# A streaming encoder layer on 8 cores: homes of the early loads, the engine that updates the prompt's thresholds, where |w| is applied, and the costs of the planner

**Profile.** How to read it: one execution, slowest core, us unless ns; L and a number is a source line. 1 busy time by engine, 2 the same in 40 slices (tenths; PEclk the granted TensorE clock), 3 DMA queues, 4 the chain that set the end, 5 groups by cost and what they waited for, 6 DMA issues and landing times.

```text
span 1300.0 us, 27715 instructions; the slowest of 8 cores (1293.0 to 1300.0 us)
## 1 busy us (share of the span) xinstructions
PE 992.8 (76%) x7908; PEld 534.3 (41%) x7908; DVE 910.8 (70%) x2196; ACT 963.1 (74%) x1704; POOL 326.9 (25%) x766
## 2 busy tenths in 40 slices
PE   2667600999989877896897888889888888777785
PEld 2423200777755434453444443434344434333332
DVE  5377877334346777877888888888888888786531
ACT  2455666655546576796996989898989998996873
POOL 4584020545311233222222222221221111110100
PEclk9756655999989888998998999999999999998998
DMA  8685000977411201101101010101010101000000
GB/s 250 199 258 144 9 0 5 269 206 193 127 62 46 79 10 57 47 15 54 58 2 57 2 58 14 44 23 36 1 57 4 55 2 57 2 17 2 17 1 17
DMA packets 62867, 83.09 MB, mean 64 GB/s; under 512 B 19328, under 2 KB 39552, under 8 KB 62720
## 3 DMA queue, kind: packets, MB, share of 16 engines
q1 hardware_dynamic: 62720, 81.33, 20.8%
HBM read 68.15 MB, written 13.09 MB: 62 GB/s over the span
## 4 chain that ended last, share of the span: by engine, by line
PE 52%; ACT 16%; issue 14%; DVE 10%; DMA 4%; POOL 2%; SPq 1%; DVEq 0%; ACTq 0%; POOLq 0%
PE psx L864 8%; ACT sb_mb L1760 6%; ACT sb_P L1768 5%; PE psx L957 4%; PE psx L1060 4%; PE psx L1062 4%; PE psx L1109 4%; PE psx L1116 3%; PE psx L1050 3%; PE psx L978 3%; PE psx L1051 3%; DVE sb_sc L1414 2%; PE psx L1087 2%; ACT sb_rr L1746 2%; DVE sb_mb L1478 1%
## 5 line engine op out<-in xcount | busy, mean ns | idle before, releaser
L1768 ACT ACTIVATE sb_P<-psx 128x512 bf16<-128x512 f32 x676 | 418.3, 625 | 116.6 <-PE psx L1036 56.6
L1478 DVE TENSOR_SCALAR_CACHE_REDUCE sb_mb<-sb_sc,sb_bis 128x1664 bf16<-128x1664 f32 (+13 forms) x159 | 243.5, 1532 | 77.6 <-POOL sb_bis L1896 75.3
L1746 ACT ACTIVATE sb_rr<-psx,sb_wabs 128x512 f32<-128x512 f32 (+4 forms) x376 | 252.5, 679 | 37.4 <-DVE sb_sc L1414 16.8
L1414 DVE SCALAR_TENSOR_TENSOR sb_sc<-sb_rr,sb_wsgn,sb_sc 128x512 f32<-128x512 f32 (+4 forms) x329 | 229.7, 698 | 28.9 <-ACT sb_rr L1746 14.7
L1760 ACT ACTIVATE sb_mb<-sb_sc,sb_bis 128x2464 bf16<-128x2464 f32 (+14 forms) x145 | 212.7, 1467 | 37.4 <-DVE sb_bis L1497 34.7
L864 PE MATMUL psx<-sb_w_in_b,sb_hT 128*128 128x512 bf16 (+2 forms) x800 | 187.4, 382 | 16.8 <-DVE sb_sga L1316 3.6
L1109 PE MATMUL psx<-sb_KA_ckv,sb_P 128*128 128x129 bf16 x1088 | 106.1, 222 | 43.7 <-ACT sb_P L1768 40.4
L978 PE MATMUL psx<-sb_KT,sb_qiT 128*128 128x512 bf16 (+3 forms) x304 | 109.7, 363 | 20.0 <-ACT sb_rr L1746 14.8
L1109 PEld LDWEIGHTS psx<-sb_KA_ckv,sb_P 128*128 128x128 bf16 x1088 | 74.3, 98 | 117.0 <-issue 96.1
L864 PEld LDWEIGHTS psx<-sb_w_in_b,sb_hT 128*128 128x128 bf16 x800 | 78.4, 103 | 102.2 <-issue 40.1
L1060 PE MATMUL psx<-sb_qbT,sb_KT 128*128 128x512 bf16 x272 | 108.4, 399 | 9.5 <-DVE sb_mb L1507 5.4
(11 more groups left out here) (236 smaller groups left out, 1862.0 us busy)
## 6 DMA issues: line engine op xcount, KB each, us to landing
sb_xb<-xp SPq DMA_DIRECT2D x32, 512.0 KB, 4.1
y_p<-sb_xb SPq DMA_DIRECT2D x16, 512.0 KB, 2.6
sb_cf<-c_ckv SPq DMA_DIRECT2D x24, 256.0 KB, 3.7
sb_cf<-c_k SPq DMA_DIRECT2D x24, 256.0 KB, 4.2
sb_cf<-c_v SPq DMA_DIRECT2D x24, 256.0 KB, 4.6
sb_cf<-c_kidx SPq DMA_DIRECT2D x18, 128.0 KB, 7.5
sb_cf<-w_out SPq DMA_DIRECT2D x4, 512.0 KB, 7.0
sb_xb<-w_out SPq DMA_DIRECT2D x4, 512.0 KB, 7.7
```

The costliest lines, as they stand in the source:

```text
L1414: e.scalar_tensor_tensor(out=dst, in0=rr[no % NRR][:, 0:n], scalar=wsgn[:, h:h + 1], in1=dst, op0=ALU.mult, op1=ALU.add).then_inc(sig("dve ...
L1478: e.tensor_scalar(out=t["mb"][:, 0:nd], in0=t["sc"][:, 0:nd], scalar1=bis[:, 0:1], scalar2=None, op0=ALU.is_ge, op1=ALU.add, accum_out=bis ...
L1746: e.activation(out=rr[no % NRR][:, 0:n], in_=w_bank("dot", key)[:, 0:n], func=AF.Relu, scale=wabs[:, h:h + 1]).then_inc(sig("act_idx", "rr ...
L1768: e.activation(out=Pt[no % 3][0:f["nk"], :], in_=bank(no % 2)[0:f["nk"], :], func=AF.Exp).then_inc(sig("act_att", "P", no), 1)
```

**Old kernel.**

| what | value |
|---|---|
| time, median of 3 | 1303.47 us (1303.44 to 1334.02) |
| profiled execution, its own time | 1301.56 us |
| span of its slowest core | 1300.0 us (the cores 1293.0 to 1300.0) |
| TensorE busy (matmul) | 992.8 us, 76% |
| ScalarE busy | 963.1 us, 74% |
| VectorE busy | 910.8 us, 70% |
| GpSimd busy | 326.9 us, 25% |
| chain that ended last | PE 52%, ACT 16%, issue 14%, DVE 10%, DMA 4% |

**Task.**

```python
def project(x, pos, ...):                     # x (b, t, 1024), w_in (1024, 2792)
    z = rmsnorm(x, norm_g) @ w_in             # columns: c_q 256, c_kv 128, k_pe 32, gate_a 512, q_b 512, k_b 128,
    ...                                       #          v_b 128, q_idx 512, k_idx 64, w_idx 8, gate_b 512
    w_idx = w_idx * (IDX_HEADS ** -0.5)

def dsa_attend(k, v, k_idx, pos_k, rel_bias, n_top, q, q_idx, w_idx, pos_q):      # n_top = 256
    dots = einsum('bthd,bsd->bths', q_idx, k_idx) * (IDX_DIM ** -0.5)
    score = einsum('bths,bth->bts', relu(dots), w_idx)
    score = where(chunk_admissible(pos_q, pos_k), score, -inf)
    _, sel = top_k(score, n_top)
    ...                                       # attention with bias over the selected keys, 8 heads, 2 KV heads

# beside it latent attention (mla_attend) over all admissible keys, 8 heads, 128+32 key columns;
# both outputs are gated, concatenated, multiplied by w_out (1024 x 1024), added to x, and normalised
```

**Change tried.**

1. Staging slots: the first eight pieces of `w_in` get eight slots, so that none of them waits. For that the transposed `w_uq` (`uqT`) moves from `sc` to `KA_ckv` and `KA_v`, and the ones columns in these are set later.
2. The loads of `w_out` are issued behind piece 23 of `w_in` and the index keys of chunk 5, cache load 0 behind the last `w_out` piece.
3. In the prompt's bisection GpSimd does all updates, also those behind VectorE's counts.
4. |w| is multiplied into the index queries as they leave PSUM (one VectorE multiply in the place of a ScalarE copy); the ReLUs carry no scale.
5. The planner's durations and its TensorE rate (2100 to 2390 columns per us) are changed, and with them the order of the instructions.

```diff
-PE_RATE = 2100.0
+PE_RATE = 2390.0
...
     def updater(it, i):
-        return "POOL" if counters(it, i) == ("ACT",) else "DVE"
+        return "DVE" if i == S else "POOL"
...
         if k == "R":
-            return {"ACT": 0.14 + width(s_[1:]) / 1100.0}
+            return {"ACT": 0.05 + width(s_[1:]) / 1200.0}
         if k == "A":
-            return {"DVE": 0.22 + width(s_[1:]) / 960.0}
+            return {"DVE": (0.13 if s_[3] else -0.1) + width(s_[1:]) / 960.0 if width(s_[1:]) > 256 else 0.4}
...
-                    "ACT": 0.57}
+                    "ACT": 0.48}
         if k == "pv":
-            return {"PE": (516 if s_[2] == "m" else 400) / PE_RATE}
+            return {"PE": 0.222 if s_[2] == "m" else 0.12}
...
-    W_SLOT = [0, 1, 2, 3, 4, 5, 0, 1, 5, 0, 1, 6, 7, 5, 0, 1, 6, 7, 5, 0, 1, 5, 0, 1]
+    W_SLOT = [0, 1, 2, 3, 4, 5, 6, 7, 0, 1, 5, 6, 7, 0, 1, 5, 6, 7, 0, 1, 5, 0, 1, 5]
...
         if k == "wout":
-            return ([("POOL", ("wout", m - 2))] if m >= 2 else [("DVE", ("wuv",))] if m == 1 else []) if en == "SP" else [("SP", s_)]
+            if en == "POOL":
+                return [("SP", s_)]
+            return [("POOL", ("wout", m - 2))] if m >= 2 else [("SP", ("ldw", 23)), ("SP", ("kidx", 5, 1))] + ([("DVE", ("wuv",))] if m == 1 else [])
...
-            return {1: [("DVE", ("bias", 1))], 2: [("POOL", ("kidx", 7, 3))]}.get(s_[1], [])
+            return {0: [("SP", ("wout", 7))], 1: [("DVE", ("bias", 1))], 2: [("POOL", ("kidx", 7, 3))]}.get(s_[1], [])
...
-    uqT = sc[0:64, 2048:4096].rearrange("p (h j) -> p h j", h=8)
+    uqT = [ka[0:64, 0:2048].bitcast(F32).rearrange("p (h j) -> p h j", h=4) for ka in (KA_ckv_t, KA_v_t)]
...
+        elif name == "g4":
+            ve.wait_ge(*at("ps_g4", i))
+            ve.wait_ge(*at("wabs", i))
...
+            e.tensor_tensor(out=qi_bt[:].rearrange("p (h d) -> p h d", h=8), in0=w_bank("g4", i).rearrange("p (h d) -> p h d", h=8),
+                            in1=wabs[:].unsqueeze(2).to_broadcast([128, 8, 64]), op=ALU.mult).then_inc(sig("dve_proj", "qi_bt", i), 1)
...
-            e.activation(out=qi_bt[:], in_=w_bank("g4", i), func=AF.Copy).then_inc(sig("act_proj", "qi_bt", i), 1)
...
-        e.activation(out=rr[no % NRR][:, 0:n], in_=w_bank("dot", key)[:, 0:n], func=AF.Relu, scale=wabs[:, h:h + 1]).then_inc(sig("act_idx", "rr", key), 1)
+        e.activation(out=rr[no % NRR][:, 0:n], in_=w_bank("dot", key)[:, 0:n], func=AF.Relu).then_inc(sig("act_idx", "rr", key), 1)
...
+        if counters(it, i) == ("ACT",):
+            ...
+        else:
+            po.wait_ge(*at("c", i, it))
+            e.tensor_scalar(out=bis[:, 7:8], in0=bis[:, 1:2], scalar1=TOPK - 0.5, scalar2=wid[:, 0, it:it + 1], op0=ALU.is_ge,
+                            op1=ALU.mult).then_inc(sig("pool_bis", "d", i, it), 1)
...
-        for k in range(6):
+        for k in range(8):
             sp_ldw(sp, k)
         for n in range(4):
             sp_kif(sp, n)
-        for k in range(6, 8):
-            sp_ldw(sp, k)
```

More of the change, by code:

```diff
@@ L125, in build_once @@
     KT = sb("KT", [128, 16, 4, 128], BF16)
-    KA_ckv = sb("KA_ckv", [128, 16, 129], BF16)
-    KA_v = sb("KA_v", [128, 16, 2, 65], BF16)
+    KA_ckv_t = sb("KA_ckv", [128, 2064], BF16)
+    KA_v_t = sb("KA_v", [128, 2080], BF16)
+    KA_ckv = KA_ckv_t[:].rearrange("p (k d) -> p k d", k=16)
+    KA_v = KA_v_t[:].rearrange("p (k g d) -> p k g d", k=16, g=2)
     nkT = sb("nkT", [128, 4, 128], BF16)
@@ L282, in build_once @@
     READ = {"hT": ("ACT", "hT", "hT"), "g0": ("DVE", "g0c", "kpe_f"), "g1": ("DVE", "g1b", "sga"), "g2": ("ACT", "g2", "qb_bt"),
-            "g3": ("ACT", "g3", "kv_f"), "g4": ("ACT", "g4", "qi_bt"), "g5": ("DVE", "g5b", "sgb"), "kT": ("DVE", "kT", "KT"),
+            "g3": ("ACT", "g3", "kv_f"), "g4": ("DVE", "g4", "qi_bt"), "g5": ("DVE", "g5b", "sgb"), "kT": ("DVE", "kT", "KT"),
             "qpe": ("DVE", "qpe", "qpe_b"), "qp": ("DVE", "qp", "qpeT"), "qb": ("ACT", "qb", "qbT"), "qi": ("DVE", "qi", "qiT"),
@@ L308, in parts @@
             name, i = s_[1:]
[L309 to L315, removed]
+            e = {"x0": {"ACT": 1.04}, "x1": {"DVE": 0.15, "POOL": 0.65}, "x2": {"DVE": 0.66}, "hT": {"ACT": 0.9}, "g0a": {"ACT": 0.62},
+                 "g0b": {"DVE": 0.25, "POOL": 0.65}, "g0c": {"DVE": 2.1, "POOL": 0.6, "SP": 0.2}, "g1a": {"ACT": 0.48}, "g1b": {"DVE": 0.6},
+                 "g5a": {"ACT": 0.48}, "g5b": {"DVE": 0.6}, "g2": {"ACT": 0.48}, "g3": {"ACT": 0.75, "POOL": 0.9, "SP": 0.3},
+                 "g4": {"DVE": 0.65}, "kT": {"DVE": 0.7}, "ql0": {"ACT": 0.48}, "ql1": {"DVE": 0.6}, "qpe": {"DVE": 2.1},
+                 "qp": {"DVE": 0.6}, "qb": {"ACT": 1.17}, "qi": {"DVE": 0.88}, "oT": {"ACT": 0.9}, "uv": {"DVE": 0.6}, "mT": {"ACT": 0.9},
+                 "y0": {"DVE": 0.6}, "y1": {"DVE": 0.6}, "ya": {"ACT": 1.04}, "yb": {"DVE": 0.15, "POOL": 0.65}, "yc": {"DVE": 1.2, "SP": 0.1},
+                 "sob": {"DVE": 0.6}}[name]
             if name == "g3" and has_idx(i):
@@ L330, in parts @@
                 return {"DVE": 0.3 + nd / 960.0, "ACT": 0.45 + m / 1200.0}
-            return {"ACT": 0.4 + n / 1200.0} if counters(*s_[1:]) == ("ACT",) else {"DVE": 0.2 + n / 960.0}
+            return {"ACT": 0.28 + n / 1200.0} if counters(*s_[1:]) == ("ACT",) else {"DVE": 0.13 + n / 957.0}
         if k == "mask":
@@ L337, in parts @@
             return {"PE": 512.0 * ((2 if u[1] == "m" else 1) + (1 if f["mask"] else 0) + (1 if f["bias"] is not None else 0)) / PE_RATE,
-                    "ACT": 0.57}
+                    "ACT": 0.48}
         if k == "pv":
-            return {"PE": (516 if s_[2] == "m" else 400) / PE_RATE}
+            return {"PE": 0.222 if s_[2] == "m" else 0.12}
         if k == "bu":
-            return {"DVE": 0.9 if s_[2] == S else 0.65} if updater(*s_[1:]) == "DVE" else {"POOL": 0.9}
+            return {"DVE": 0.93 if s_[2] == S else 0.62} if updater(*s_[1:]) == "DVE" else {"POOL": 0.75}
         if k == "cvw":
@@ L346, in parts @@
             return {"SP": 0.2, "POOL": 0.7, "PE": 0.25, kic_engine(s_[2]): 0.5 if s_[2] % 2 == 0 else 0.36}
-        return {"wqs": {"DVE": 2.0}, "wcA": {"PE": 1.1, "ACT": 0.6}, "wcB": {"PE": 1.1, "ACT": 0.6}, "pad": {"POOL": 6.0, "DVE": 0.1},
+        return {"wqs": {"DVE": 2.0}, "wcA": {"PE": 1.1, "ACT": 0.6}, "wcB": {"PE": 1.1, "ACT": 0.6}, "pad": {"POOL": 6.0, "DVE": 0.3},
                 "ldw": {"SP": 0.1}, "wuv": {"DVE": 0.45}, "consts": {"SP": 0.3}, "bw": {"DVE": 0.6}, "mfin": {"DVE": 2.2}, "dfin": {"DVE": 2.2}, "x": {"SP": 0.1}, "y": {"SP": 0.1},
@@ L379, in after @@
             if n == 1:
-                out.append(("PE", ("wcB", 3)))
+                out += [("PE", ("wcB", 3)), ("SP", ("consts",))]
             if n == 2:
@@ L390, in after @@
                          "ql0": [("DVE", "kT")], "ql1": [("DVE", "kT")], "qpe": [("DVE", "kT")], "qp": [("DVE", "qpe")],
-                         "qb": [("ACT", "g2")], "qi": [("ACT", "g4")], "mT": [("DVE", "uv")], "y0": [("ACT", "mT")], "y1": [("ACT", "mT")]}.get(name, []):
+                         "qb": [("ACT", "g2")], "qi": [("DVE", "g4")], "mT": [("DVE", "uv")], "y0": [("ACT", "mT")], "y1": [("ACT", "mT")]}.get(name, []):
                 C(e, n, i)
@@ L452, in after @@
                     if has_idx(i) and pi is not None:
-                        out.append(("ACT", ("R",) + last_idx[pi]))
+                        C("DVE", "g4", pi)
                 else:
@@ L461, in after @@
             elif name == "g4":
-                P("g4", i), P("qi", pi)
+                P("g4", i), P("qi", pi), C("ACT", "g3", i)
             elif name == "kT":
@@ L508, in after @@
                 out.append(("PE", ("D",) + key))
-                C("ACT", "g3", i)
                 if rr_no[key] >= NRR:
@@ L532, in after @@
             if it == 0 and i == S:
-                out += [("DVE", ("cvw", 18)), ("POOL", ("cvw", 21))]
+                out += [("DVE", ("cvw", 20)), ("POOL", ("cvw", 23))]
             return out
@@ L537, in after @@
         if k == "mask":
-            return [("DVE", ("bu", NITER - 1, s_[1]))]
+            return [(updater(NITER - 1, s_[1]), ("bu", NITER - 1, s_[1]))]
         if k == "qk":
@@ L595, in after @@
         if k == "pad":
-            return [("POOL", s_)] if en == "DVE" else []
+            return [("POOL", s_), ("PE", ("wcB", 3))] if en == "DVE" else []
         if k == "ldw":
             m = w_before(s_[1])
-            return [("PE", ("wcB", 3))] if m is None else [(cv_engine(m), ("cvw", m))] if m >= 8 else []
+            return [(cv_engine(m), ("cvw", m))] if m >= 8 else []
         if k == "cvw":
@@ L730, in build_once @@
     target[("wqs",)] = 4.0
-    target[("pad",)] = 10.0
+    target[("pad",)] = 26.0
     spread(target, 5.0, 18.0, *one(*[("wcA", q) for q in range(6)] + [("wcB", q) for q in range(4)]))
@@ L857, in pe_wc_b @@
             h, jc = 2 * q + j // 2, j % 2
```

(38 more changed lines are left out.)

3 lines of the change are left out of this document (removed).

**Predicted.** It took the set-up as waiting for transfers, with search and stream hanging on the last score sum, and ScalarE as the prompt's fullest engine. It summed 1303.5 - 25 (set-up) - 8 (prompt) = 1270 us, range 1248 to 1290 us.

**Outcome.** Change in run time: -2.6%.

The changed kernel took 1267.63 us in the median (1267.31 to 1272.03), the kernel before 1303.45 us in the same runs (1301.9 to 1334.02). The ratio is 0.9736 with a 95% interval of 0.9721 to 0.9752, so it is faster by 2.6%, about 34 us.

The account below looks back on a forecast made before the run.

Parts of the forecast that it names:

- 25 us from the set-up: Set-up: first index product 9 us earlier plus scores 16 us shorter, expected to reach the end whole.
- 8 us from the prompt: Prompt: of 60 us of VectorE freed, 8 us counts, together with whatever the new instruction order gives.
- VectorE isn't the limit there: Prompt: ScalarE is the fullest engine, 92.6 us of 100, against VectorE's 83.3 and TensorE's 84.7.
- The 60 us forecast as freed: Prompt: GpSimd's updates take 0.43 us from VectorE at each of 140 steps, 60 us in all.
- loses only some fifteen small copies: Prompt: ScalarE sheds only some fifteen small copies, which VectorE gets back as multiplies.
- the 9 us forecast for it: Set-up: with eight slots the pieces land in one go, bringing the first index product, read at 52.6 us, forward 9 us.
- The 72 sums: Set-up: sums of the samples' scores on VectorE, 0.76 us each, 55 us in all, yet taking 89 us.
- 16 us more: Set-up: with w_out behind the keys the scores take about 73 us, not the full 89.
- Whatever the new order gives: Prompt: any gain from the new order of instructions, counted within the 8 us.
- The rival that was feared: Prompt: attention waits for masks, 1 us per step at worst a third of the time, +45 us, 1323 us; slower-by-over-2% chance 0.04.

**Why the prediction was right in its sum and wrong in its parts.**

The forecast was 1270 us, in a range of 1248 to 1290, against 1267.6 us measured: 25 us from the set-up and 8 us from the prompt. Two terms were mis-sized, in opposite directions, and made up for each other: in the median of the cores the time up to the end of the stream of the cache fell by 10 us and the prompt by 23 us. That the sum came within 3 us was luck.

**Main cause.** Most of the gain was made in the prompt, by work taken off VectorE and ScalarE. Two parts of the change alone, GpSimd making all of the prompt's threshold updates and |w| multiplied into the index queries, took the kernel before from 1303 to 1278.2 us, 24 of the 34 us. In the changed kernel the updates weigh most. With them put back on VectorE it took 1292.7 us instead of 1267.6, which is 24 us by the ratios. With GpSimd still making them but VectorE repeating them for nothing, in an unchanged order, it was again 24 us slower. So VectorE's own time in its in-order queue is what the move gave: in the kernel before each pair of update instructions held it 0.48 us in the median, 140 times. The 24 us are not the share of this move in the whole, for in the kernel before it gave 8 us alone and 16 us beside the |w| part.

**The prompt, forecast 8 us, measured about 23.** The 8 us were meant for the freed VectorE time and the new order. Put into the kernel before alone, the updates on GpSimd gave just that, 8 us (1 to 16). Two things were missed. One is the price of the ReLU's scale, below. The other is the step "VectorE isn't the limit there", read from busy times of 92.6 us in 100 for ScalarE against 83.3 for VectorE. In the changed kernel it was wrong: the median prompt took 937.5 us before, 914.9 us after, 939.2 us with the updates back and 941.0 us with the idle repeats. A likely reason, not tested by itself, is that the engines feed each other in turn. From 400 to 1200 us on one core of the kernel before, TensorE waited 17.0 us for ReLUs to free what an index product writes, and VectorE waited 53.3 us for thresholds from GpSimd. The 60 us forecast as freed are the sum of the durations, and instructions overlap: VectorE's busy time fell by 42 us with the updates alone (910.8 to 868.3 us), and its queue was freed of 67 us by estimate (0.48 us x 140). Of these 24 us came out of the changed kernel's time and 8 out of the old one's.

**ScalarE "loses only some fifteen small copies" was wrong.** The forecast priced the ReLU's scale at nothing. A ReLU of 128x512 that reads its scale per partition took 737 ns, one without 624 ns, in the same order of instructions. All ReLUs together went from 252.5 to 210.8 us, but they overlap with their neighbours: with nothing but the scale put back ScalarE's busy time rose by 28 us. The Trainium skill has this price in "ScalarE: Activation LUTs", section "What ACT_TABLE_LOAD costs": an activation with immediate scale and bias has the lower fixed cost, and "each `[128,1]` pointer operand adds ≈ 93 ns". The trace has 113 ns by the durations and 90 ns by the start of the next instruction (0.57 against 0.48 us). In time the scale was worth 7 us: with nothing but it put back the kernel took 1274.2 us. The whole |w| part gave 9 us when put into the kernel before alone.

**Whether the two reliefs need each other is not shown.** Put into the kernel before alone, the updates on GpSimd gave 8 us, |w| in the index queries 9 us, both 24 us. The surplus of 7 us lies within the interval of the first (1 to 16), and in the median prompt it is about 1 us (9.0, 9.2 and 19.3 us). That moving the updates is worth more in the changed kernel (24 us) than in the old one is measured, but the |w| part explains at most part of it: beside the |w| part, with the old homes and durations, the move was worth 16 us, and 10 us of the median prompt against 24 us. The rest hangs on the new homes or the new durations. With the updates on VectorE these made the median prompt 11 us longer (928.3 to 939.2 us), with the updates on GpSimd 3 us shorter (918.2 to 914.9 us); the two were not told apart. Of the |w| part, which is worth (0.9937 - 0.9814) x 1303 = 16 us once the updates are moved, the scale explained 7 us in the changed kernel; whether the rest is the copy off ScalarE (8.9 us busy in the trace before) or the projection that no longer waits for the last ReLU was not told apart.

**The set-up, forecast 25 us, measured about 10.** First, a row was misread: the chain's row of an index product at 52.6 us was taken for the first one. The chain's list gives only its longest pieces. By the view of the tile the first index product ran on one core at 34.7 us before and at 39.4 us after, in the median of the cores at 34.8 and 36.4 us, so the 9 us forecast for it didn't come. Eight pieces in one go also share the transfers: on one core, up to 110 us, the pieces of 464 KB took 10.7 us from issue to landing in the median instead of 8.9, the first index keys 12.1 instead of 9.1. The 72 sums were not all 0.76 us either, for the first of each chunk took 0.49 us and those of the last chunk, 32 keys wide, about 0.25 us; together they are some 48 us and not 55. Second, "16 us more" from w_out behind the keys. The transfers did get out of the way (76% busy from 75 to 100 us before, 50% after), but VectorE filled up, from 30.7 to 43.1 us busy between 50 and 100 us, with weights and projections that stand before the last sums, and the search began 4.6 us earlier (143.9 against 148.5 us; 141.7 against 146.8 us in the median of the cores). That the order holds the sums back is seen with the planner's old durations: the search then began at 135.1 us. With slots and load order as before, the median search began at 147.5 us, the stream ended 5 us later, and the kernel took 1272.2 us: about 4 us of the 34.

**"Whatever the new order gives"** was close to nothing: with the old durations and rate in the planner the kernel took 1269.4 us, with an interval that overlaps that of the changed kernel. Undone together with the homes the two are worth 10 us (1278.2 us against 1267.6), more than the 4 and 1 us that each costs alone.

**The rival that was feared**, attention waiting for masks because of GpSimd's longer chain, did not come. Behind a count two instructions of GpSimd now follow, 0.39 and 0.19 us in the median, where the forecast counted one of 0.30 us. VectorE did wait longer for GpSimd's thresholds (76.7 against 53.3 us, 400 to 1200 us on one core), but TensorE waited for masks as little as before, 5.4 against 5.5 us.

**What to carry to other kernels.**

Time freed on an engine that shows 83% busy can still count. Price a tiny instruction by how long it holds the queue until the next other work starts, not by its duration: a pair of dependent instructions on one number per partition held VectorE 0.48 us with other work between them and the count they read, and 0.60 us directly behind it, for 0.43 us of durations. To find whether an engine's time is what counts, let it repeat the removed work for nothing in an unchanged order; that answers in one run what undoing the change mixes up with a new schedule. Look where the repeats stand, as here they took more of the queue than the original. The worth of one step depends on the rest of the kernel: the same move gave 8, 16 and 24 us in three of them. Measure it by adding it to the old kernel and by taking it out of the new one, and compare all cores of a trace before reading a difference of a few us.

**What the runs showed of the hardware.**

- A per-partition scale lengthened an activation of 128x512 from PSUM by 113 ns (737 against 624 ns, 288 of each, same order) and one of 128x256 by 120 ns (516 against 396 ns). The next instruction started 0.57 us behind its start with the scale and 0.48 us without, in three runs of each kind, so it took 0.09 us of the queue.
- A VectorE instruction on one number per partition took 207 to 219 ns in the median, an index sum over 32 numbers 0.24 to 0.25 us, one over 512 numbers 0.75 us. The Trainium skill says in "VectorE: DVE Perf Modes", section "The TRN2 errata — SBUF-src ops pay a fixed extra latency per instruction", that VectorE and ScalarE operations that read SBUF run slower than the specification "by a fixed cost per instruction". These rows agree that a fixed part of about 0.2 us dominates the small ones.
- The first update instruction (a comparison and a multiply on one number per partition) had a median of 207 ns on VectorE and of 297 to 388 ns on GpSimd (L1896 and L1900). It was slower, and its longest were over 1.1 us, yet the kernel gained.

```profile
L1900 POOL TENSOR_SCALAR sb_bis<-sb_bis,sb_wid x140: 288/388/1199, 416.0 to 1222.4; 128x1 f32<-128x1 f32 x140
...
L1896 POOL TENSOR_SCALAR sb_bis<-sb_bis,sb_wid x126: 287/297/1231, 419.0 to 1219.1; 128x1 f32<-128x1 f32 x126
```
